# Delta rule: 16-wide diagonal blocks solved on GpSimd through DRAM, three doublings instead of six, with two smaller reorderings

### Which function is being tuned?

```python
big_g = jnp.cumsum(g, axis=-1)
diff = big_g[..., :, None] - big_g[..., None, :]
decay = jnp.where(incl, jnp.exp(jnp.where(incl, diff, 0.0)), 0.0)
kb = k * beta[..., None]
lmat = jnp.where(strict, jnp.einsum('bhnid,bhnjd->bhnij', kb, k) * decay, 0.0)
t_inv = triangular_solve(lmat + eye, eye, lower=True, unit_diagonal=True)
u = t_inv @ (v * beta[..., None]);  w = t_inv @ (kb * jnp.exp(big_g)[..., None])
def step(state, xc):                       # one chunk after the other
    v_new = uc - wc @ state
    new_state = state * cd + kd.T @ v_new
    o = qd @ state + aqk @ v_new
```

### Which lines change?

Per visit, the eight 16x16 diagonal blocks of L of each of the eight heads (64 blocks) are written to DRAM by eight DMAs and read back with one block per partition; GpSimd inverts them by forward substitution (15 steps of a multiply and a subtract), and the inverses and their transposes go back through DRAM into block-diagonal `base` and `base_T` by sixteen DMAs. Levels 4 to 6 of the doubling remain. TensorE's `zed(g, 0, h)` waits for the last of these DMAs. Visits are prepared two ahead, so L and two other buffers have three copies; five working buffers move into xT's and vT's room, and xT is loaded again afterwards. The two smaller parts: the first tap goes to ScalarE and the Silu is done one chunk later, in place; and the two-term split moves into the end of `peer_scatter`, with its buffers allocated ahead of it.

```diff
# gdn_qkv: after linear_split's copy of a chunk to raw
-        def squash(eng, ch):
-            eng.wait_ge(tapped.h, tapped.at(5) + ch * 5)
-            eng.activation(spans(qkvT[:, bass.ds(ch, 1), :].rearrange("p a t -> p (a t)")), acc[:], ACT.Silu).then_inc(freed.h, 1)
+    def convolve(dve, ch):
+        dve.wait_ge(first.h, first.at(ch + 1))
+        for t in range(1, 5):
+            if t > 1:
+                dve.wait_ge(tapped.h, tapped.at(4 * ch + t - 1))
+            dve.scalar_tensor_tensor(out=acc(ch), in0=shifted(ch, t), scalar=tap(ch, t), in1=acc(ch),
+                                     op0=ALU.mult, op1=ALU.add).then_inc(tapped.h, 1)
+    def squash(act, ch):
+        act.wait_ge(tapped.h, tapped.at(4 * ch + 4))
+        act.activation(acc(ch), acc(ch), ACT.Silu)
+    def first_tap(act, ch, emptied):
+        act.wait_ge(emptied.h, emptied.at(4 + ch + 1))
+        act.activation(acc(ch), shifted(ch, 0), ACT.Copy, scale=tap(ch, 0)).then_inc(first.h, 1)
+        if ch:
+            squash(act, ch - 1)
+        if ch == 23:
+            squash(act, ch)
...
# gdn_tiles, TensorE: order of one visit
-                    turn(g, 0)
...
-                    for lv in range(1, LEVELS):
-                        zed(g, lv, 0)
-                        if lv <= 2 and g:
-                            onward(g - 1, lv - 1)
-                        if 3 <= lv <= 4 and g + 1 < G:
-                            rows(g + 1, lv - 3)
-                        if 5 <= lv <= 6 and g + 1 < G:
-                            keys(g + 1, lv - 5)
-                        zed(g, lv, 1)
-                        prod(g, lv, 0)
-                        prod(g, lv, 1)
+                    zed(g, 0, 0)
+                    if g:
+                        ws(g - 1, 0)
+                    zed(g, 0, 1)
+                    if g:
+                        ws(g - 1, 1)
+                    prod(g, 0, 0)
+                    if g:
+                        onward(g - 1, 0)
+                    prod(g, 0, 1)
+                    if g:
+                        onward(g - 1, 1)
+                    zed(g, 1, 0)
+                    if g + 2 < G:
+                        rows(g + 2, 0)
+                        rows(g + 2, 1)
+                    zed(g, 1, 1)
+                    prod(g, 1, 0)
+                    prod(g, 1, 1)
+                    zed(g, 2, 0)
+                    if g + 2 < G:
+                        keys(g + 2, 0)
+                    zed(g, 2, 1)
+                    prod(g, 2, 0)
+                    prod(g, 2, 1)
+                    if g + 2 < G:
+                        keys(g + 2, 1)
                     uw(g, 0)
                     uw(g, 1)
...
# gdn_tiles, GpSimd
+                def solve(g):
+                    d = VISITS[g][0]
+                    A = grid(low[0:64], d)
+                    Y = grid(solution[0:64, d], False)
+                    T = grid(part[0:64], False)
...
+                    pool.wait_ge(moved.h, moved.at(moved_by(g, IN)))
+                    pool.tensor_copy(Y, grid(eye[0:64], False)).then_inc(solved.h, 1)
+                    for i in range(SIDE - 1):
+                        rest, to = slice(i + 1, SIDE), slice(0, i + 1)
+                        shape = [64, SIDE - 1 - i, i + 1]
+                        pool.wait_ge(solved.h, solved.at(EYE + SOLVE * g + 2 * i + 1))
+                        pool.tensor_tensor(T[:, rest, to], A[:, rest, i:i + 1].broadcast_to(shape),
+                                           Y[:, i:i + 1, to].broadcast_to(shape), ALU.mult).then_inc(solved.h, 1)
+                        pool.wait_ge(solved.h, solved.at(EYE + SOLVE * g + 2 * i + 2))
+                        pool.tensor_tensor(Y[:, rest, to], Y[:, rest, to], T[:, rest, to], ALU.subtract).then_inc(solved.h, 1)
+                    pool.wait_ge(solved.h, solved.at(EYE + SOLVE * g + SOLVE - 1))
+                    pool.tensor_copy(grid(solution[0:64, 1 - d], True), Y).then_inc(solved.h, 1)
...
+                for g in range(G):
+                    mask(g, 1, 0)
+                    mask(g, 1, 1)
+                    if g + 1 < G:
+                        solve(g + 1)
+                    mask(g, 2, 0)
+                    mask(g, 2, 1)
+                    if g + 2 < G:
+                        weigh(g + 2, 0)
+                        weigh(g + 2, 1)
+                    if g + 1 < G:
+                        mask(g + 1, 0, 0)
+                        mask(g + 1, 0, 1)
+            @block.sync
+            def _(sp):
+                for g in range(G):
+                    sp.wait_ge(l_done.h, l_done.at(nth(g, 1)))
+                    for c in range(BLOCKS):
+                        x = slice(SIDE * c, SIDE * c + SIDE)
+                        sp.dma_start(blocks[g, :, c].rearrange("h i j -> i h j"),
+                                     L[x, g % 3, :, :, x].rearrange("p h a j -> p (h a) j")).then_inc(moved.h, DMA_DONE)
+                    sp.wait_ge(moved.h, moved.at(moved_by(g, OUT)))
+                    sp.dma_start(low[0:64], blocks[g].rearrange("h c i j -> (h c) (i j)")).then_inc(moved.h, DMA_DONE)
+                    sp.wait_ge(solved.h, solved.at(EYE + SOLVE * (g + 1)))
+                    sp.dma_start(inverses[g].rearrange("h c w i j -> (h c) (w i j)"),
+                                 solution[0:64].rearrange("p w n -> p (w n)")).then_inc(moved.h, DMA_DONE)
+                    sp.wait_ge(moved.h, moved.at(moved_by(g, SOLVED)))
+                    if g:
+                        sp.wait_ge(x_done.h, x_done.at(zth(g - 1, 0, 1)))
+                    for c in range(BLOCKS):
+                        x = slice(SIDE * c, SIDE * c + SIDE)
+                        for w, to in enumerate((base, base_T)):
+                            sp.dma_start(to[x, :, :, x].rearrange("p h a j -> p (h a) j"),
+                                         inverses[g, :, c, w].rearrange("h i j -> i h j")).then_inc(moved.h, DMA_DONE)
+                    sp.wait_ge(moved.h, moved.at(moved_by(g, BACK)))
...
# peer_scatter, end of the VectorE and ScalarE programs (TwoTerms holds two_terms' loops unchanged)
+                terms.vector(dve)
...
+                act.wait_ge(written[0].h, written[0].at(DMA_DONE * (tiles // 2)))
+                terms.scalar(act)
```

More of the change, by code:

```diff
@@ L35 @@
 LEVELS = 7
+SIDE = 16
+BASE = 4
 AH = 16
@@ L100, in constant_arrays @@
     }
-    for lv in range(LEVELS):
+    for lv in range(BASE, LEVELS):
         s = 1 << lv
@@ L163 @@
 DELTA = ("past_f", "past_b", "present_f", "present_b") + tuple(
-    f"lev{t}{lv}" for lv in range(LEVELS) for t in ("", "T"))
+    f"lev{t}{lv}" for lv in range(BASE, LEVELS) for t in ("", "T"))
 CONSTS = Pack([(k, v.shape[1]) for k, v in constant_arrays().items() if k not in LATE + DELTA])
@@ L411, in empty @@
                 if after:
-                    after(eng, ch)
+                    after(eng, ch, psum_free)
             @block.scalar
@@ L651, in gdn_qkv @@
     a0 = PARAMS.at["conv_w"][0]
-    tapped, freed = k.sig("conv_tapped"), k.sig("conv_free")
+    tapped, first = k.sig("conv_tapped"), k.sig("conv_first")
     flat = lambda ap: ap.rearrange("p o s t -> p (o s) t")
     spans = lambda ap: ap.rearrange("p (s t) -> p s t", s=2)
[L655 to L678, removed]
-        def squash(eng, ch):
-            eng.wait_ge(tapped.h, tapped.at(5) + ch * 5)
-            eng.activation(spans(qkvT[:, bass.ds(ch, 1), :].rearrange("p a t -> p (a t)")), acc[:], ACT.Silu).then_inc(freed.h, 1)
-        linear_split(k, parts, DC, TALL, 3 * D, evac, stream=stream, after=squash, beside=convolve)
@@ L684, in gdn_qkv, with _, acc, shifted @@
-    tapped.done(5 * 24)
-    freed.done(24 + 1)
+    with k.nc.Block() as block:
+        @block.vector
+        def _(dve):
+            dve.memset(raw[:, :, :, 0:2], 0.0)
+            dve.memset(raw[:, :, :, SEQ + 2:SEQ + 4], 0.0)
+    def acc(ch):
+        return spans(qkvT[:, ch])
+    def shifted(ch, t):
+        return flat(raw[:, ch % 2:ch % 2 + 1, :, t:t + SEQ])
+    def tap(ch, t):
+        return params[:, ch * 5 + a0 + t:ch * 5 + a0 + t + 1]
+    def evac(eng, psum, ch):
+        return eng.activation(flat(raw[:, ch % 2:ch % 2 + 1, :, 2:SEQ + 2]), spans(psum), ACT.Copy)
@@ L688, in normalise_heads @@
+    def first_tap(act, ch, emptied):
[5 more added lines that the diff above has]
+            squash(act, ch)
+    linear_split(k, parts, DC, TALL, 3 * D, evac, stream=stream, after=first_tap, beside=convolve)
+    first.done(24)
+    tapped.done(4 * 24)
 def normalise_heads(k, vT, heads, T, consts, mean, mult, begin=(), ada=None):
@@ L886, with gdn_tiles @@
 VISITS = ((0, 0), (1, 1), (0, 1), (1, 0), (0, 2), (1, 3), (0, 3), (1, 2))
-def gdn_tiles(k, qT, kT, k_tok, v_tok, consts, deltas, gcT, gc, beta, e_rest, beta_eg, chunk_e, state, vn, oT):
+def gdn_tiles(k, qT, kT, k_tok, v_tok, consts, deltas, gcT, gc, beta, e_rest, beta_eg, chunk_e, state, vn, room, oT):
     nc = k.nc
@@ L897, in gdn_tiles @@
     G = len(VISITS)
-    LAST = LEVELS - 1
```

(158 more changed lines are left out.)

144 lines of the change are left out of this document (64 added, 80 removed).

### Where does the old version spend its time?

The page is one execution under the profiler, slowest core; times in us unless marked ns, Lnnn a source line. Parts: engine busy times, 40 slices in busy tenths (PEclk is TensorE's granted clock), DMA queues, the critical chain, the costliest instruction groups (busy, mean ns, idle before and its releaser), DMA issues. The chain is left out here.

```text
span 4696.2 us, 60793 instructions
## 1 busy us (share of the span) xinstructions
PE 3808.9 (81%) x20917; PEld 2778.0 (59%) x20917; DVE 2335.2 (50%) x4530; ACT 1578.2 (34%) x2663; POOL 170.6 (4%) x148
## 2 busy tenths in 40 slices
PE   5879997796869999999788559999538777777766
PEld 3649996554757777787556459998426422222222
DVE  3726664399956666666455968887251200000001
ACT  2323433213834444444233356675111211111111
POOL 0004431000000000000000000000000000000000
PEclk8979998897989999999899779999758888878888
DMA  4130002241764444444301089995401299999996
GB/s 160 54 144 1 1 1 72 83 177 38 224 208 179 179 176 170 172 171 174 128 36 66 16 267 347 318 316 182 192 36 63 86 428 428 428 427 428 428 427 277
DMA packets 302748, 905.03 MB, mean 193 GB/s; under 512 B 18672, under 2 KB 138736, under 8 KB 277104
## 3 DMA queue, kind: packets, MB, share of 16 engines
q1 hardware_dynamic: 302576, 902.68, 50.5%
HBM read 851.24 MB, written 51.38 MB: 192 GB/s over the span
## 5 line engine op out<-in xcount | busy, mean ns | idle before, releaser
L1822 PE MATMUL pd<-h_parts,u_parts 128*128 128x512 f32 x2048 | 484.8, 395 | 46.8 <-DVE u_parts L1908 46.8
L1835 PE MATMUL po<-act_parts,v_parts 128*128 128x512 f32 x2048 | 481.4, 392 | 11.1 <-DVE v_parts L1913 8.6
L1822 PEld LDWEIGHTS pd<-h_parts,u_parts 128*128 128x128 f32 x2048 | 384.3, 188 | 141.7 <-DVE u_parts L1908 47.0
L1835 PEld LDWEIGHTS po<-act_parts,v_parts 128*128 128x128 f32 x2048 | 382.4, 188 | 105.5 <-DVE v_parts L1913 23.2
L2945 PE MATMUL pb<-moe_ring,moe_xs 128*32 128x512 f32 x2048 | 331.6, 761 | 137.4 <-DMA moe_ring<-in_moe_gu 124.4
L2996 DVE TENSOR_TENSOR moe_hidden<-moe_silu,pg 128x512 f32<-128x512 f32 x16 | 11.0, 688 | 660.4 <-PE pg L2934 493.1
L2028 PE MATMUL pd<-h_parts,u_parts 128*128 128x256 f32 x2048 | 265.6, 283 | 43.1 <-DVE u_parts L2107 43.1
L2028 PEld LDWEIGHTS pd<-h_parts,u_parts 128*128 128x128 f32 x2048 | 262.2, 191 | 53.4 <-DVE u_parts L2107 43.6
L393 PE MATMUL ps<-h_terms,w_terms 128*128 128x512 f32 x960 | 230.4, 400 | 51.2 <-DVE w_terms L406 51.2
L2038 PE MATMUL po<-v_parts,act_parts 128*128 128x512 f32 x1024 | 255.5, 392 | 0.1
L2961 PE MATMUL pd<-moe_ring,moe_hidden 128*32 128x512 f32 x1024 | 165.5, 784 | 102.4 <-DMA moe_ring<-in_moe_down 88.2
(11 more groups left out here) (459 smaller groups left out, 6300.9 us busy)
## 6 DMA issues: line engine op xcount, KB each, us to landing
moe_ring<-in_moe_gu SPq DMA_DIRECT2D x128, 2048.0 KB, 26.7
u_stream<-in_peer_u SPq DMA_DIRECT2D x256, 512.0 KB, 6.4
v_stream<-in_peer_v SPq DMA_DIRECT2D x256, 512.0 KB, 5.5
moe_ring<-in_moe_down SPq DMA_DIRECT2D x64, 2048.0 KB, 26.2
ada_ring<-in_ada_w SPq DMA_DIRECT2D x24, 2048.0 KB, 13.4
peer_gates<-gate_stage SPq DMA_DIRECT2D x6, 8192.0 KB, 30.3
g_stream<-peer_gates SPq DMA_DIRECT2D x128, 256.0 KB, 5.2
w_stream<-in_gdn_w_in SPq DMA_DIRECT2D x8, 2048.0 KB, 8.7
```

Source lines behind the costliest of these rows:

```text
L1822: m = pe.matmul(pd[:, j, 0:T], us[:, j, w, c], h[:, w, c], start=(c + w == 0), stop=(c == DC - 1 and w == 1))
L1835: m = pe.matmul(po[:, (c + b) % 4, 0:T], vs[:, j, w, (c + b) * P:(c + b) * P + P], aparts[:, 4 * half + j, w], start=(j + w == 0), stop=(j ...
```

### How fast was the old version?

| | |
|---|---|
| median of 3 runs | 4698.08 us (4695.1 to 4699.06) |
| profiled execution, and its span | 4698.0 us, 4696.2 us |
| mean granted TensorE clock | 0.892 |
| delta stage: 600 to 640 us, busy of 40 us | TensorE 38.4, VectorE 26.8, ScalarE 17.4, GpSimd 19.1 |
| last product of the delta stage | near 764 us |
| convolution taps on VectorE (24 chunks, 87.4 to 234.7 us) | 24 x 481 ns and 96 x 752 ns |
| Silu of the convolution, ScalarE's wait for it | 24 x 632 ns, 101.3 us |
| split into two terms, first ScalarE copy, wide layer | 1317.3 us; first expert product 1332.1 us |
| the same, narrow layer | first expert product 2784.9 us |

### Faster or slower?

New time over old: 0.9662, so faster.

The kernel now takes 4539.77 us (median of 4, 4535.55 to 4543.3) against 4698.57 us (4 runs beside it): a ratio of 0.9662, 95% interval 0.9645 to 0.9679, or 159 us less. The profiled execution has a span of 4538.3 us and a mean granted clock of 0.887. These are lines of its page; GpSimd is now busy in fewer slices, but more tenths of them.

What follows compares the result with a forecast made beforehand. The prediction took the transfer-and-solve loop, no longer TensorE, to pace the delta rule: 88 us less there, about 8 from the convolution and about 20 from the split, together about 115, giving 4585 us, range 4530 to 4655.

Steps and rivals of the forecast that it cites:

- What bounds the delta rule: Delta rule: TensorE bounds a visit of 49.8 us; cutting 54 groups to 34 leaves a floor of 30 us.
- The length of the round of transfers: Added delta-rule loop, once per visit: 18.7 us of stores and loads plus a 13 us GpSimd solve, near 32 us.
- The tail of 38 us: End of the delta rule, after the last loop: last doublings, outputs and state take 38 us, ending at 676 us.
- The loop, no longer TensorE, sets the pace: Delta-rule visits: the transfer-and-solve loop, about 36 us with queued masks and slower clock, paces them; stage 88 us less.
- The convolution's term: Convolution: first tap on ScalarE and late Silu let the projection run nearer to TensorE's work, about 8 us gained.
- The split: Two-term split before the expert stages: 15 and 10 us move under the last gate store, gaining about 20 us.
- Reloading xT hides: Second load of xT, after its room was lent to working buffers: claimed to be hidden; no separate size given.

### Why was the prediction right in direction and 45 us short?

The forecast was 4585 us, the result 4539.77, 159 us less than before instead of 115 and near the lower end of the range of 4530 to 4655. The change won because TensorE bounded the delta rule and lost 20 of its 54 groups of four products per visit; a visit went from about 51 to 32 us. With the old delta rule put back alone the kernel took 4658.8 us, so this part is worth 119 of the 159 us; the two-term split is worth 24 (4564.0 us with it and its buffers put back), and the convolution, by difference, 16.

- **What bounds the delta rule, right.** At 0.89 us a group, 54 groups before and 34 after, the forecast set a floor of 30 us under a visit. The trace has 30.9 us of TensorE in a visit. The forecast's 49.8 us for a visit before is the mean of a first one of 46.1 us and three of 51.1.
- **The length of the round of transfers, right.** In a round SyncE stores the blocks of L and loads them, GpSimd solves, and SyncE stores the inverses and loads them. For this 18.7 us of transfers and 13 us of solve were forecast, near 32; measured are 18.0 and 12.4, together 30.3 us. (The forecast's own prices, 0.41 us an issue and 2.3 us to land, give 5.6 us for the eight stores and not its 5.3; measured are 4.7.) The first blocks were to be back 32 us after L was first ready; they were back 31 us after. The tail of 38 us came as forecast (593.5 to 632 us).
- **"The loop, no longer TensorE, sets the pace", at 36 us: wrong, and the main miss.** Four microseconds were added for masks behind the solve and for a slower clock; in the steady visits the granted clock stayed at 1.00 and a visit took 31.96 us. The round is started by VectorE's last product of L, which follows TensorE, and because L is prepared two visits ahead, a whole visit lies between the store of the blocks and their use. With eight loads instead of sixteen, 3.1 us less in the round, an undisturbed visit stayed at 31.95 us; with the solve's operations left out, 11 us less, it took 31.42. Seven visits took 227 us instead of the 252 forecast: 25 us of the 45. In the traces the whole stage gained 116 us where 88 were forecast.
- **But only just.** With the solve made twice the kernel took 4636 us, 96 us more; the solve grew by 12.5 us, and so did a visit. The way through the solve and the masks behind it is so near to TensorE's work that what is added there shows at once. It does set the pace at the ends: the first doubling starts 38 us after the first keys' products instead of 7, and with the solve left out the kernel was 28 us faster, 20 of them gained before the second visit began.
- **The convolution's term, 8 us forecast, 16 to 19 measured: mis-sized.** The forecast gave no sum for it. By difference of the runs it is 16 us, and in the traces the stretch from the first tap to the last Silu fell from 148.1 to 129.0 us. Chunks went from 6.28 us ((231.9 - 87.4) / 23) to 5.44 ((214.4 - 89.3) / 23). Before, ScalarE waited for VectorE's taps in every chunk and only then split the next weights, so TensorE waited for these. The groups by line of the kernel before, 100 to 225 us, and of the one after, 100 to 210, show that TensorE's wait for the split of its weights went from 11.0 us to none, and that ScalarE now waits for TensorE. The products themselves follow closer as well, 0.227 us each against 0.238, at a granted clock of 1.00 in both windows:

```profile
L393 PE MATMUL ps<-h_terms,w_terms 128*128 128x512 f32 x482 | 114.7, 394 | 11.0 <-DVE w_terms L406 11.0
...
L682 ACT ACTIVATE qkvT<-conv_acc 128x512 f32<-128x512 f32 x19 | 12.0, 632 | 82.7 <-DVE conv_acc L678 82.7
```

```profile
L395 PE MATMUL ps<-h_terms,w_terms 128*128 128x512 f32 x487 | 110.5, 389 | 0.0
...
L673 ACT ACTIVATE qkv_raw<-ps 128x512 f32<-128x512 f32 x21 | 12.6, 598 | 54.4 <-PE ps L395 54.4
```

- **The split, 20 us forecast, 24 measured: the size is near by luck, the account is not right.** The forecast took 20 us of the whole gap from the split's first copy to the first expert product, 15 and 10 us. Part of that gap is the load and split of the first expert weights, which stayed; 13 us were saved there. The rest was not in the forecast: the wide expert stage takes 916 us instead of 929, the narrow one 483 instead of 476. With the split and its buffers put back together, both went back. The place of the buffers is the likely cause; which buffer does it, and how, was not tried.
- **Reloading xT hides, right as far as the trace shows.** The stretch behind the delta rule, in which xT is loaded again, is 2.9 us shorter, not longer.

### What carries over to other kernels?

When work leaves a bounding engine for a chain of transfers and small operations, ask what starts a round of that chain and how far ahead its result is needed: a round that is started by the engine itself, a whole stage ahead, costs next to nothing in the steady visits until it is longer than the engine's stage, and then it costs in full. Pay attention to the ends, where nothing covers the round. And ask of an engine that feeds the bounding one what it waits for before it does so: the convolution gained by what ScalarE no longer waited for.

### What did the runs show of the hardware?

Some of VectorE's operations with both inputs in SBUF are slower where GpSimd works beside them. In a steady visit of the changed kernel, one that writes L (L1102) took 1.23 us beside a product of GpSimd. With the last masks moved ahead of the solve on GpSimd, that product was over before it, and it took 0.69 us:

```profile
453.65 1.03 POOL L1247 TENSOR_TENSOR L<-L,beta 128x512 f32<-128x512 f32 x1
...
454.00 1.23 DVE L1102 SCALAR_TENSOR_TENSOR L<-aqk_T,delta_consts 128x512 f32<-128x512 f32 x1
```

```profile
478.23 1.03 POOL L1247 TENSOR_TENSOR L<-L,beta 128x512 f32<-128x512 f32 x1
...
479.75 0.69 DVE L1102 SCALAR_TENSOR_TENSOR L<-aqk_T,delta_consts 128x512 f32<-128x512 f32 x1
```

This goes with half a microsecond of a visit: with the masks moved, or the solve's operations left out, TensorE waited for VectorE's results 0.8 and 0.6 us in all between 400 and 580 us, where the changed kernel has 4.4 us, and visits went from 31.96 to 31.4 us. In the one visit of 34.9 us the same operation took 2.54 us. The product that forms `q_decayed_T` takes 1183 ns in the mean, where it took 684 before, but it stayed as slow in those two runs (1186 and 1282 ns), so it is not what held TensorE. The subtraction in `spread`, with one input in PSUM, stayed (687 ns against 691). The Trainium skill (SBUF — State Buffer, section Who interferes with whom) says that a VectorE instruction with two SBUF inputs contends with a GpSimd instruction that reads SBUF, and one with at most one such input, outside the modes that use two ports, does not; the trace agrees.

A transfer of 8 KB in pieces of 64 bytes landed in 1.5 to 1.8 us; what cost time was the issue, 0.43 us each and 0.47 apart, 7.4 us for sixteen. The Trainium skill (DMA: Bandwidth & Descriptors, section Issuing engines are not separate DMA queues) calls the issuing time usually small beside the DMA itself; here that holds for one transfer, 0.43 us against 1.8, but sixteen issues in a row take four times the landing of one, and the measurement decides. Issue from a second engine was not tried.

After its wait of 23.8 us for the first blocks TensorE took 3.76 us for sixteen passes, at a granted clock of 0.50; the same count took 1.95 us nine microseconds later, at 1.00. That is 0.22 and 0.11 us a pass, the lower and the higher of its two levels, 1.2 and 2.4 GHz.

In one solve of the changed kernel (438.98 to 451.30 us) GpSimd's short operations took 0.21 us for 15 elements per partition and 0.30 for 64, and followed one another in 0.29 to 0.40 us, each waiting for the one before. The last two, of 15 elements, took 0.67 and 0.54 us; VectorE worked on operands in SBUF from 449.23 to 450.54 us.
